# A decoder block's first stage: the retention state as (xn^T Kz)^T Wv, with keys and tokens of the first half kept in SBUF

**Profiler page.** One profiled execution on the slowest core, in us unless ns is written; L12 is line 12 of the kernel. 1 busy time (PEld: TensorE's weight loads), 2 busy tenths in 40 slices (PEclk: granted clock), 3 DMA queues, 4 the chain that ended last, 5 costly groups with the idle time before them and its releaser, 6 DMA issues.

```text
span 5603.9 us, 68519 instructions; the slowest of 8 cores (5573.5 to 5603.9 us)
## 1 busy us (share of the span) xinstructions
PE 4032.9 (72%) x24248; PEld 2186.6 (39%) x24248; DVE 1592.1 (28%) x2553; ACT 1709.6 (31%) x3478; POOL 634.0 (11%) x838
## 2 busy tenths in 40 slices
PE   2644654877777676777777777787878668888888
PEld 1222221544444444333333333333333245555555
DVE  1222231354555555222222222222222100100000
ACT  1121121444444444232323333232323222222222
POOL 0000001010010100010101010101010122222222
PEclk9776776998888898888888888888888889999999
DMA  6122114536283620424242323333232320000000
GB/s 114 53 75 82 54 57 111 89 63 124 60 142 68 97 49 20 140 70 138 70 137 82 125 94 113 103 104 114 93 116 91 125 98 31 31 31 31 31 31 31
DMA packets 359192, 460.44 MB, mean 82 GB/s; under 512 B 52208, under 2 KB 310000, under 8 KB 356976
## 3 DMA queue, kind: packets, MB, share of 16 engines
q1 hardware_dynamic: 312144, 399.44, 21.7%
q0 software_dynamic: 46720, 56.63, 8.3%
HBM read 458.14 MB, written 95.42 MB: 99 GB/s over the span
## 4 chain that ended last, share of the span: by engine, by line
PE 63%; DVE 12%; ACT 8%; DMA 7%; issue 6%; SPq 2%; POOL 0%; DVEq 0%; ACTq 0%; POOLq 0%
PE pb L838 12%; PE pb L1231 8%; PE pb L1214 8%; PE pb L380 6%; PE pb L552 5%; PE pb L857 4%; PE pb L567 4%; PE pb L932 4%; PE pb L941 2%; DMA arena<-w_in_b 2%; DVE arena L693 2%; DVE arena L321 1%; ACT arena L980 1%; DVE arena L668 1%; DMA arena<-xnT_d 1%
## 5 line engine op out<-in xcount | busy, mean ns | idle before, releaser
L838 PE MATMUL pb<-arena 128*128 128x512 bf16 x3072 | 702.0, 393 | 222.3 <-DMA arena<-w_in_b 222.2
L838 PEld LDWEIGHTS pb<-arena 128*128 128x128 bf16 x3072 | 307.8, 101 | 612.3 <-issue 273.1
L552 PE MATMUL pb<-arena 128*128 128x512 bf16 x1728 | 423.8, 389 | 123.8 <-DVE arena L668 63.1
L1231 PE MATMUL pb<-arena 128*128 128x512 bf16 x2048 | 475.1, 397 | 1.6 <-POOL arena L1157 1.6
L1214 PE MATMUL pb<-arena 128*128 128x256 bf16 x4096 | 451.4, 273 | 0.9 <-DVE arena L1173 0.9
L1148 ACT ACTIVATE arena<-pb 128x256 bf16<-128x256 f32 x512 | 196.5, 384 | 749.7 <-PE pb L1214 742.2
L1214 PEld LDWEIGHTS pb<-arena 128*128 128x128 bf16 x4096 | 401.5, 98 | 51.6 <-issue 1.2
L380 PE MATMUL pb<-arena 128*128 128x512 bf16 x1536 | 350.9, 393 | 92.4 <-DMA arena<-xnT_d 92.4
L1157 POOL TENSOR_TENSOR arena<-arena 128x256 bf16<-128x256 bf16 x512 | 313.0, 612 | 823.2 <-ACT arena L1148 823.2
L1057 POOL TENSOR_TENSOR arena<-arena 128x512 bf16<-128x512 f32 x128 | 147.6, 1153 | 1839.2 <-ACT arena L980 1839.2
L567 PE MATMUL pb<-arena 128*128 128x128 bf16 x3744 | 252.5, 229 | 104.5 <-ACT arena L621 104.5
(11 more groups left out here) (108 smaller groups left out, 5018.9 us busy)
## 6 DMA issues: line engine op xcount, KB each, us to landing
arena<-w_in_b SPq DMA_DIRECT2D x128, 1024.0 KB, 5.1
arena<-xnT_d SPq DMA_DIRECT2D x12, 4096.0 KB, 19.7
arena<-wb_b SPq DMA_DIRECT2D x32, 1024.0 KB, 5.1
arena<-x_prev SPq DMA_DIRECT2D x32, 512.0 KB, 8.2
xnT_d<-arena SPq DMA_DIRECT2D x16, 1024.0 KB, 5.6
arena<-xnT_d SPq DMA_DIRECT2D x16, 1024.0 KB, 11.2
arena<-x_main SPq DMA_DIRECT2D x32, 512.0 KB, 6.8
w_in_b<-w_in POOLq DMA_DIRECT2D x8, 2048.0 KB, 28.4
```

What stands on the lines that cost most here:

```text
L552: ins = e.matmul(pb[bk], lhsT=W_A[:, i3, kc, g, :], rhs=X[:, kc, ts * 512:(ts + 1) * 512], start=kc == 0, stop=kc == 7)
L838: ins = e.matmul(ps, lhsT=wv[:, kc, blk * 128:(blk + 1) * 128], rhs=XT[:, kc, :], start=kc == 0, stop=kc == 7)
L1231: ins = e.matmul(pb[5 + k % 3], lhsT=hT[:, kc, sub * 128:(sub + 1) * 128], rhs=wdn_s[:, kc, grp * 512:(grp + 1) * 512], start=kc == 0, sto ...
```

**Old kernel.**

| what | before |
|---|---|
| measured time, median of 2 runs | 5689.86 us (5613.15 to 5766.57) |
| the profiled execution: its own time | 5605.83 us |
| its span on the slowest core, core 2 | 5603.9 us |
| spans of the 8 cores | 5573.5 to 5603.9 us |
| TensorE matmuls busy | 4032.9 us (72%) |
| VectorE busy | 1592.1 us (28%) |
| ScalarE busy | 1709.6 us (31%) |
| GpSimd busy | 634.0 us (11%) |
| mean granted TensorE clock, core 2 | 0.851 |
| moved by DMA | 460.44 MB |

**Computes.**

```python
def retention(q, k, v):          # q, k: (B, S, 4, 256); v: (B, S, 4, 512)
    ...
    zeta = jnp.exp(log_g[None, :] * (C - 1.0 - idx[:, None]))
    g_chunk = jnp.exp(log_g * C)
    kc = (k.astype(jnp.float32) * (dk ** -0.5)).reshape(B, N, C, H, dk)
    kz = kc * zeta[None, None, :, :, None]

    def step(state, xs):
        q_i, kz_i, v_i = xs
        cross = jnp.einsum('bqhd,bhdv->bqhv', q_i, state)
        state = state * g_chunk[None, :, None, None] + jnp.einsum('bkhd,bkhv->bhdv', kz_i, v_i)
        return state, cross
    ...

def reference(x, norm1_g, w_in, ...):
    ...
    xn = rmsnorm(x, norm1_g[l])
    qa, ka, va, qr, kr, vr, gr, gate_a, gate_b = [xn @ wl[:, bounds[i]:bounds[i + 1]] for i in range(len(IN_SPLITS))]
    ...                          # dilated attention of qa, ka, va -> o_a
    o_r = retention(qr..., kr..., vr...)
    o_r = head_groupnorm(o_r, ...) * jax.nn.silu(gr)
    y = jax.nn.sigmoid(gate_a) * (o_a @ w_proj_a[l]) + jax.nn.sigmoid(gate_b) * (o_r @ w_proj_b[l])
    x = x + y @ w_out[l]
    xn2 = rmsnorm(x, norm2_g[l])
    x = x + jnp.square(jax.nn.relu(xn2 @ w_up[l])) @ w_down[l]
```

**Patch.** The state is regrouped. With xn the normed tokens of the first half and Kz the decayed keys, Kz^T (xn Wv) is computed as (xn^T Kz)^T Wv, so that no values are projected. The decay of each token to the end of the half is one table (zprev), so the sum runs over 32 tiles in PSUM with no decay of a running state. The first stage then has three parts: (1) for each of 32 tiles of the first half: norm into xnp, which stays in SBUF, transposes, and two groups of 8 matmuls for the keys, with the transposed tile read from SBUF (stg), the results kept in Kz; (2) 16 sums "u" of 32 matmuls each (xnp^T Kz), with norm and transposes of two tiles of the own half behind each; (3) 8 groups of 8 matmuls with Wv give the state. The value weights take the place of the first half of Kz when its 8 sums are done. Only the chunks from 4 on are stored as xnT (the attention reads nothing below token 2048), and no chunk is loaded back. Buffers: xin 3 to 5, ssx and xnb 2 to 4. The small constants come as one packed tensor in one DMA in place of eight DMAs, four of which were transposing ones of single elements.

The lines taken out (they are in the kernel above) and those of other parts are left out here.

```diff
...
+    zp = np.empty((128, 32, 4), np.float64)
+    for t in range(32):
+        zp[:, t, :] = np.exp(lg[None, :] * (4095.0 - (t * 128 + p[:, None]))) / 16.0
+    c["zprev"] = zp.reshape(128, 128).astype(np.float32)
...
+    cpack = G([NPACK], F32)
+    gq = cpack[:, 256:268]
+    gk = cpack[:, 268:280]
+    gng = cpack[:, 280:296]
+    gnb = cpack[:, 296:312]
+    zeta16 = cpack[:, 312:316]
+    zprev = cpack[:, 316:444]
...
+    stg = [C.at(GBASE + 8192 * i, [8, 512], BF16) for i in range(3)]
     C = Carver(arena, SBASE)
...
+    KZ_OFF = C.off
+    Kz = [C([32, 512], BF16) for _ in range(2)]
+    wv_s = C.at(KZ_OFF, [8, 2048], BF16)
+    xnp = C([32, D], BF16)
+    WK_OFF = C.off
+    wk = C([8, D], BF16)
+    UT = C.at(WK_OFF, [8, D], BF16)
+    NX = 5
+    xin = [C([D], F32) for _ in range(NX)]
     g1bc = C([1, D], F32)
...
     junk = C([D], BF16)
...
+    ssx = [C([1], F32) for _ in range(4)]
+    xnb = [C([D], BF16) for _ in range(4)]
...
+    def n_src(tt):
+        return (x_prev if tt < 32 else x_main)[(tt % 32) * 128:(tt % 32 + 1) * 128, :]
+
+    def n_dst(tt):
+        return xnp[:, tt, :] if tt < 32 else xnb[tt % 4]
+
+    def stg_stores(c):
+        return len([k for k in range(4, c + 1) if k % 3 == c % 3])
+
+    r_order = [("t", 0), ("t", 1)]
+    for p_ in range(32):
+        r_order.append(("k", p_))
+        if p_ + 2 < 32:
+            r_order.append(("t", p_ + 2))
+    for u_ in range(16):
+        r_order += [("u", u_), ("t", 32 + 2 * u_), ("t", 33 + 2 * u_)]
...
     def sp_r(e):
+        e.dma_start(out=xin[0], in_=n_src(0)).then_inc(s_xin[0], 16)
+        e.dma_start(out=cpack, in_=c_pack).then_inc(s_cpack_in, 16)
         e.dma_start(out=g1bc, in_=norm1_g.partition_broadcast(128)).then_inc(s_g1, 16)
...
+        for tt in range(1, 64):
+            if tt >= NX:
+                e.wait_ge(s_nxb, tt - NX + 1)
+            e.dma_start(out=xin[tt % NX], in_=n_src(tt)).then_inc(s_xin[tt % NX], 16)
+            if tt >= 27 and tt % 4 == 3:
+                c = (tt - 8) // 4
+                e.wait_ge(s_nevA, c * 2 + 2)
+                e.wait_ge(s_nevD, c * 2 + 2)
+                e.dma_start(out=xnT_v[:, :, c * 512:(c + 1) * 512], in_=stg[c % 3]).then_inc(s_stg[c % 3], 16)
+        for c in range(14, 16):
+            e.wait_ge(s_nevA, c * 2 + 2)
+            e.wait_ge(s_nevD, c * 2 + 2)
+            e.dma_start(out=xnT_v[:, :, c * 512:(c + 1) * 512], in_=stg[c % 3]).then_inc(s_stg[c % 3], 16)
 
     def pool_r(e):
...
+        for i in range(2):
+            e.dma_start(out=wk[:, :, i * 512:(i + 1) * 512],
+                        in_=w_in_f[:, :, C_KR + i * 512:C_KR + (i + 1) * 512]).then_inc(s_wk[i], 16)
+        e.wait_ge(s_ru, 8)
+        for h in range(4):
+            e.dma_start(out=wv_s[:, :, h * 512:(h + 1) * 512],
+                        in_=w_in_f[:, :, C_VR + h * 512:C_VR + (h + 1) * 512]).then_inc(s_wv[h], 16)
+
+    def stg_free(e, tt):
+        c = tt // 4
+        if c >= 3:
+            if c - 3 >= 4:
+                e.wait_ge(s_stg[c % 3], 16 * stg_stores(c - 3))
+            if c - 3 < 8:
+                e.wait_ge(s_rk, 2 * (4 * (c - 3) + 4))
 
     def act_r(e):
         e.wait_ge(s_const, 1)
+
+        def norm(tt):
+            ss = ssx[tt % 4]
+            if tt >= 4:
+                e.wait_ge(s_nxb, tt - 3)
+            e.wait_ge(s_xin[tt % NX], 16 * (tt // NX + 1))
+            e.activation(out=junk, in_=xin[tt % NX], func=AF.Square, accum_out=ss).then_inc(s_nss)
+            e.wait_ge(s_nss, 3 * tt + 1)
+            e.activation(out=ss, in_=ss, func=AF.Ln, bias=epsc, scale=1.0 / D).then_inc(s_nss)
+            e.wait_ge(s_nss, 3 * tt + 2)
+            e.activation(out=ss, in_=ss, func=AF.Exp, scale=-0.5).then_inc(s_nss)
+
+        norm(0)
+        norm(1)
         for kind, i in r_order:
...
+            if kind == "t":
+                if i + 2 < 64:
+                    norm(i + 2)
+                if i % 2 == 0:
+                    e.wait_ge(s_ntr, i + 1)
+                    stg_free(e, i)
+                    sub = i % 4
+                    e.copy(out=stg[(i // 4) % 3][:, :, sub * 128:(sub + 1) * 128],
+                           in_=pbh[4][:, 0:1024].rearrange("p (k t) -> p k t", k=8)).then_inc(s_nevA)
+            elif kind == "k":
+                e.wait_ge(s_rk, 2 * i + 1)
+                for hh in range(2):
+                    ins = e.activation(out=Kz[0][:, i, hh * 256:(hh + 1) * 256],
+                                       in_=pb[(2 * i) % 4][:, hh * 256:(hh + 1) * 256], func=AF.Identity,
+                                       scale=zprev[:, i * 4 + hh:i * 4 + hh + 1])
+                ins.then_inc(s_rkA)
+            elif i % 2 == 0:
+                e.wait_ge(s_ru, i + 1)
+                e.copy(out=UT[:, i % 8, (i // 8) * 512:(i // 8 + 1) * 512], in_=pb[6]).then_inc(s_ruA)
         for hc in range(8):
...
+            e.wait_ge(s_rs32, hc + 1)
             ins = e.copy(out=Sbf[:, hc, :], in_=S32[:, hc, :])
         ins.then_inc(s_sbf)
...
     def dve_r(e):
+        e.wait_ge(s_cpack_in, 16)
+        e.memset(epsc, EPS)
+        e.memset(ones, 1.0)
+        e.tensor_copy(out=ident, in_=cpack[:, 0:128])
+        e.tensor_copy(out=ones_h, in_=cpack[:, 128:256])
+        e.tensor_scalar(out=gq, in0=gq, scalar1=float(128.0 ** -0.5), scalar2=None, op0=ALU.mult).then_inc(s_const)
+        e.wait_ge(s_const, 1)
         e.wait_ge(s_g1, 16)
...
+
+        def norm(tt):
+            e.wait_ge(s_nss, 3 * tt + 3)
+            if tt >= 36:
+                e.wait_ge(s_ntr, tt - 3)
+            e.scalar_tensor_tensor(out=n_dst(tt), in0=xin[tt % NX], scalar=ssx[tt % 4], in1=g1bc[:, 0, :],
+                                   op0=ALU.mult, op1=ALU.mult).then_inc(s_nxb)
+
+        norm(0)
+        norm(1)
         for kind, i in r_order:
...
+            if kind == "t":
+                if i + 2 < 64:
+                    norm(i + 2)
+                if i % 2 == 1:
+                    e.wait_ge(s_ntr, i + 1)
+                    stg_free(e, i)
+                    sub = i % 4
+                    e.tensor_copy(out=stg[(i // 4) % 3][:, :, sub * 128:(sub + 1) * 128],
+                                  in_=pbh[5][:, 0:1024].rearrange("p (k t) -> p k t", k=8)).then_inc(s_nevD)
+            elif kind == "k":
+                e.wait_ge(s_rk, 2 * i + 2)
+                for hh in range(2):
+                    ins = e.tensor_scalar(out=Kz[1][:, i, hh * 256:(hh + 1) * 256],
+                                          in0=pb[(2 * i + 1) % 4][:, hh * 256:(hh + 1) * 256],
+                                          scalar1=zprev[:, i * 4 + 2 + hh:i * 4 + 3 + hh], scalar2=None, op0=ALU.mult)
+                ins.then_inc(s_rkD)
+            elif i % 2 == 1:
+                e.wait_ge(s_ru, i + 1)
+                e.tensor_copy(out=UT[:, i % 8, (i // 8) * 512:(i // 8 + 1) * 512], in_=pb[7]).then_inc(s_ruD)
+        for k in range(3):
+            e.wait_ge(s_stg[k], 16 * stg_stores(13 + (k - 13) % 3))
+        for hc in range(8):
+            e.wait_ge(s_rst, hc + 1)
+            e.tensor_copy(out=S32[:, hc, :], in_=pb[hc % 4]).then_inc(s_rs32)
...
     def pe_r(e):
         e.wait_ge(s_const, 1)
         for kind, i in r_order:
...
+            if kind == "t":
+                e.wait_ge(s_nxb, i + 1)
+                if i >= 2:
+                    e.wait_ge(s_nevD if i % 2 else s_nevA, i // 2)
+                for kc in range(8):
+                    ins = e.transpose(out=pbh[4 + i % 2][:, kc * 128:(kc + 1) * 128],
+                                      in_=n_dst(i)[:, kc * 128:(kc + 1) * 128], identity=ident)
+                ins.then_inc(s_ntr)
+            elif kind == "k":
+                e.wait_ge(s_nevD if i % 2 else s_nevA, i // 2 + 1)
+                for cg in range(2):
+                    if i == 0:
+                        e.wait_ge(s_wk[cg], 16)
+                    if i >= 2:
+                        e.wait_ge(s_rkD if cg else s_rkA, i - 1)
                     for kc in range(8):
...
+                        ins = e.matmul(pb[(2 * i + cg) % 4], lhsT=stg[(i // 4) % 3][:, kc, (i % 4) * 128:(i % 4 + 1) * 128],
+                                       rhs=wk[:, kc, cg * 512:(cg + 1) * 512], start=kc == 0, stop=kc == 7)
+                    ins.then_inc(s_rk)
             else:
...
+                half, db = divmod(i, 8)
+                if i >= 2:
+                    e.wait_ge(s_ruD if i % 2 else s_ruA, i // 2)
+                e.wait_ge(s_rkD if half else s_rkA, 30)
+                for tt in range(32):
+                    if i == 0 and tt == 30:
+                        e.wait_ge(s_rkA, 32)
+                    if i == 8 and tt == 30:
+                        e.wait_ge(s_rkD, 32)
+                    ins = e.matmul(pb[6 + i % 2], lhsT=xnp[:, tt, db * 128:(db + 1) * 128], rhs=Kz[half][:, tt, :],
+                                   start=tt == 0, stop=tt == 31)
+                ins.then_inc(s_ru)
+        for hc in range(8):
+            h = hc // 2
```

(161 more changed lines are left out.)

**After the run.** Change in run time: -10.5%.

The profiled execution of the changed kernel took 5000.73 us, its slowest core 4999.2 us. The median of 11 executions was 5443.33 us (5000.73 to 5520.10), beside 5709.31 us (5607.71 to 6135.52, 10 executions) for the kernel before. The ratio is 0.8951, 95% interval 0.8909 to 0.8993: the change makes the kernel about 10.5% faster.

What follows compares the result with a forecast made beforehand. The first stage was taken as bound by TensorE's remaining work: 237 + 15 + 45 us, plus start 35 and end 15, together 347 us, 591 less than before. From 5604 us this gave 5015 us, between 4960 and 5110.

Steps and rivals of the forecast that it cites:

- less work: First stage: value projections and the reload are removed, leaving 512 matmuls for keys and 512 for the sums on TensorE.
- the norm laid beside matmuls: First stage: norm runs beside long matmul work, ScalarE and x loads keeping pace with about 4.2 us of TensorE a tile.
- the old cycle: First stage before: about 109 us, with projections 44.5, some 15 to the state, about 50 waiting for eight tiles and reload.
- 1024 matmuls for keys and sums: First stage, TensorE: 512 for keys and 512 for sums at 0.232 us each, 237 us.
- The transposes: First stage, TensorE: 512 transposes, 62 us at the old rate and half at full clock, so about 45 us.
- The start: Start of the first stage: about 35 us, the first x tile going first but the key weights needed too.
- The state: First stage, TensorE: 64 matmuls for the state, 15 us.
- The end: End of the first stage: last store and copies of the state, about 15 us.
- its way to a slower kernel: First stage: norm's loads collide with weight casts, 16 us a tile against 4.2, about 5700 us; chance of slower 0.01.
- The clock: First stage: with matmuls back to back the granted clock should stay near 1.00, against 0.50 in the old norm stretches.
- The later stages: Everything after the first stage: depends on nothing that changes, so no change in time was counted.

**Why the prediction missed its range though its sum came close.**

**The main cause.** The first stage ended at 312.8 us in place of 938.2, a gain of 625 us, and the rest of the kernel took 4686.4 us in place of 4665.7. Before, TensorE stood idle for 463 of the stage's first 936 us: after each chunk's projections and state groups some 56 us went by while eight norm tiles went through one after the other, some 6 us each, and a chunk was reloaded in 10, with nothing of the norm ahead of the transposes. The changed kernel leaves TensorE idle for 40 of 311 us, and has 704 fewer matmuls of 512 columns. The steps from the old to the new stage, by kernels run in between, with what TensorE waits for at the transposes (for the norm, or for the copy out of PSUM that makes room) and at the projections for the reload:

| kernel | stage end | gain | waits at the transposes | for the reload |
|---|---|---|---|---|
| before | 938 us | | 358 us | 92 us |
| norm two tiles ahead, loads no longer held up by stores and reload, tiles still eight in a row | 654 us | 284 us | 169 us | 9 us |
| also the tiles laid between the projections, all 1792 matmuls kept | 546 us | 107 us | 73 us | 11 us |
| the changed kernel: regrouped state with 1088 matmuls, tiles in SBUF, earlier start | 313 us | 234 us | 25 us | none |

The split holds for this order of the steps; tiles laid between the projections with no norm ahead were not tried.

Of the last 234 us, 704 fewer matmuls at 0.216 us make 152 us, and the first projection at 37.1 us in place of 91.8 makes 55 us. About 27 us are left, although the changed kernel has a stall of 11 us of its own. In the intermediate kernel TensorE waits 22 us for the copies and the decayed state on VectorE, which the changed kernel does not have; the rest was not isolated. That matmuls in the changed stage have their full price is shown: with 1024 put back at the side, the stage was 224 us longer, 0.218 us each.

**The attribution.** The prediction named two sources, less work and the norm laid beside matmuls. It did not see that the norm stretch was long mostly because of its own chain. With the norm two tiles ahead and the queue cleared, but the tiles still in a row, 284 of the 392 us were gained: by the waits in the table some 189 from the chain of the tiles and 83 from the reload, which is no longer waited for although it is still made. In the changed kernel the overlap of the own half is worth only 60 us: with these 32 tiles behind the sums the stage ended at 372 us, at 2.6 us a tile. The prediction also read the old cycle as 15 us of state work and 50 us of waiting. The chain has 9 us (from the last projection at 273.9 us to 283.3) and 56 us (to 339.9); the sum does not use the two numbers.

**The sum, term by term.** The stage was put at 347 us and took 313.
- 1024 matmuls for keys and sums were priced at 0.232 us, a rate that was read from 192 matmuls behind a pause, of which the first 7 took 3.14 us. They took 0.216 us (16 in 3.45 us), 221 us in place of 237. The Trainium skill, "TensorE: Matmul & The Clock Gate", section "Wait — 56ns, not 53.3ns?", states 215.7 ns from start to start for 512 columns at full clock and 55.6 ns for 128 columns. This trace agrees: 0.216 us, and 0.45 us for eight transposes.
- The transposes were put at 45 us. At 0.45 us a tile, with the clock at its full level (granted clock 1.00), 64 tiles come to 29.
- The start was put at 35 us and took 37.1. It waits for the key weights, as the prediction allowed for. The state was put at 15 us and took 13.8.
- The end was put at 15 us and took 2.2 us behind the last matmul, because copies of the state and the last store run beside the matmuls of the state.
- A stall of 11 us near the end of the sums was not in the sum. The prediction had that collision of input loads with weight loads as its way to a slower kernel; it is real but small. With one of the four value-weight loads it was gone and the stage ended at 302 us. For that slower kernel the prediction gave about 5700 us; 64 tiles at 16 us in place of 4.2 add 755 us to its 5015, which is 5770.

**The clock.** The prediction that it would stay near 1.00 in the stage held: 0.99 over 311 us, where the old stage had 0.78, with stretches at 0.50, the lower level of 1.2 GHz, in which TensorE was busy 7 of 51 us.

**The later stages.** They were taken to be unchanged and took 21 us more on the slowest cores. On all eight cores they took 4642.6 to 4665.7 us before and 4666.9 to 4686.4 us after. It is spread: 4 us more until the attention's first matmul, 5 us in the attention, 10 us in the retention stage, where the waits for its weights from HBM are 231 us in place of 222, and 2 us in the MLP. The intermediate kernel with the tiles between the projections has 4650.1 to 4687.5 us behind its stage, the one with the tiles in a row 4646.8 to 4675.1, so these do not tell whether the regrouped state has a part in it. The cause stays open.

**The time.** 5015 us was forecast, between 4960 and 5110. The profiled execution took 5000.7 us, but the measured median was 5443.3 us, outside the range. The step that failed is the one from the profile to the metric: the sum started from the profiled 5604 us, although the two measured times of before were 5613 and 5767 us, and the range put at nothing the executions in which a die is granted a lower clock. There were 7 of 11, with a mean granted clock of 0.75 to 0.80 in place of 0.87 on the slower die and times of 5337 to 5520 us, so the median is one of them. What sets this clock was not shown. Without them the ratio is 0.8951 (0.8909 to 0.8993), and 5015 over 5604 is 0.895. That this is so close is partly luck: the sum was 34 us too high for the first stage and 21 us too low for the later ones.

**What to carry to other kernels.**

When an engine waits in a stretch of small serial steps, price the chain of one step first, with how far ahead it runs and what its queue waits for, before moving the stretch beside other work: here 284 us came from the first (some 189 from the tiles' chain, 83 from the reload) and 107 from the second. Once TensorE is busy without a break, a stage's time can be summed from matmul counts at the rate of an unbroken run (0.216 us for 512 columns here), and then fewer matmuls are worth their full time. Look at the spread of the measured times before a range is set on a profile's span.

**What the runs showed of the hardware that was not expected.**

- Casting weight loads of GpSimd's queue beside input loads made one input tile of 512 KB land after 27.5 us where the median was 6.9; with three of the four weight loads left out the latest tile landed after 10.8 us and the stall was gone. Whether the cast matters, or only the bytes, was not tried.
- With 32 norm tiles in a row and five input buffers, the loads and the stores of the normed chunks together moved 285 GB/s at a DMA share of 0.99, 2.6 us a tile, where the old norm stretches moved 114 GB/s at 0.40. The rate of the DMA engines had not been the limit there.
